# K and Q tiles in turns with their norms behind each, all conv taps on VectorE, value halves in separate banks, function tables loaded by hand

## The chip, the cores and the metric

The kernel runs on all 8 cores of one Trainium2 chip, in one launch. Each core computes 128 of the 1024 positions, and no core talks to another: what a core needs of its neighbours' work it computes again. The time is that of the slowest core, in microseconds of the device.

A core has these engines: TensorE (PE in the profile; its weight loads are PEld), VectorE (DVE), ScalarE (ACT), GpSimd (POOL) and SyncE (SP). SyncE here only issues transfers.

## The reference

Two layers over x of 1 x 1024 x 1024 in float32. The change lies in the mixer of the first layer:

```python
def conv_attn_mixer(h, w_in, conv_w, conv_b, conv_ln_g, conv_ln_b, qn_g, kn_g, rel_bias, w_out):
    z = h @ w_in
    a_lin, a_gate, q, k, v = jnp.split(
        z, [CONV_WIDTH, 2 * CONV_WIDTH, 2 * CONV_WIDTH + ATT_WIDTH,
            2 * CONV_WIDTH + 2 * ATT_WIDTH], axis=-1)
    a = a_lin * jax.nn.sigmoid(a_gate)
    a = causal_dwconv(a, conv_w, conv_b)
    a = jax.nn.silu(layer_norm(a, conv_ln_g, conv_ln_b))
    o = chunked_rel_attention(q, k, v, qn_g, kn_g, rel_bias)
    return jnp.concatenate([a, o], axis=-1) @ w_out
```

Each part (lin, gate, q, k, v) is 512 wide. The convolution has 31 taps for each of the 512 channels. The attention has 8 heads of 64; q and k are divided by their root mean square over each head's 64 values; a query sees its own chunk of 64 and the 8 chunks before it, with a bias by distance. Then come a ConvFFN (gate, up and down products with a hidden width of 2816), and as second layer a gated MLP with position mixing and another ConvFFN.

## The kernel before, in words

Each core works on a window of 832 columns (`WIN`; positions lie along the columns, features over the 128 partitions). It is split in 448 older columns (`OLD`) and 384 newer ones (`NEW`), as one PSUM bank holds 512. Keys and values are needed on the whole window, queries and the conv output only on the last 258 columns (`MIX`).

**Weights** stream in tiles of 128 x 1024, two to a transfer of 1 MB, which SyncE starts (`load`) into `raw`. ScalarE writes the high part `wh` of a tile (`split`, L1075), VectorE or GpSimd the low part `wl` (`low`, L1357 and L495). A product takes three passes in a reduced float32 format (`three`, `passes`, L613): high by high, low by high, high by low. The tiles of the mixer in order: 8 for lin and gate; 8 for keys and queries, the four K tiles and then the four Q tiles, a tile for a pair of heads; 4 for values, each of which is gone through for seven groups of 128 tokens (28 steps, numbered `g`); 8 for the output.

**K and Q stage.** After tile n VectorE reads its sum out of PSUM times the root of the first norm (`kq_raw`), ScalarE squares that (`kq_square`, L1143, output `sqk`), and TensorE sums the squares over each head by a product with `headsel`, whose eight columns stand for the eight heads (`key_sums`, L717, L718, L720). It does so one tile later, and adds up all K tiles in two banks and all Q tiles in a third, in eight rows. After the last one ScalarE makes the roots of all at once, by Ln and Exp (`kq_root`). In the V stage TensorE spreads them from eight rows to 128 in twelve pieces (`spread_roots`, L738, one behind each of steps g = 5 to 16), VectorE multiplies (`kq_norm`, L1442), ScalarE writes the high parts, VectorE the low parts.

**Convolution.** The 120 taps that follow the first of each channel block are spread over two engines. GpSimd does the 30 of block 0 in two instructions each (L536, L538); VectorE does the 90 of blocks 1 to 3 (`taps`, L1411): 14 beside each K tile, 4 beside each Q tile, 18 after them. TensorE then takes mean and variance (`conv_mean`, `conv_var`) at g = 17 and 21 of the V stage, and ScalarE applies Silu (L1206) in that stage.

**V stage.** The two halves of the value features use the same four banks, so the second half waits for the first to be copied out (`value_bank`). A small attention for the two first columns of `MIX` (`halo_scores`, `halo_turn`) stands at g = 20 and 25.

**Attention.** 16 units, one for each head pair, head and half of the queries. A unit s goes through scores (TensorE), maxima (VectorE), exponentials (ScalarE, L1213), division (VectorE, L1501), `turn` (TensorE, L835, transposes in five blocks), `p_left` and `p_right` (the copies out, ScalarE and VectorE), values (TensorE, L857) and `o_high` and `o_low` (ScalarE L1227, VectorE L1514). Each engine does its part for a different unit in a step of the loop over s, so that every step has scores(s), turn(s-2) and values(s-3).

The order on each engine is written out by hand in one block for each, with semaphores between them; no scheduler takes part.

## Time and profile before

| | |
|---|---|
| median of 2 runs | 693.38 us (692.84 to 693.92) |
| profiled execution | 692.97 us |
| its span on the slowest core (core 6) | 691.2 us |
| spans of the 8 cores | 680.6 to 691.2 us |
| busy on core 6: TensorE | 664.2 us, 96% |
| VectorE | 365.5 us, 53% |
| ScalarE | 294.3 us, 43% |
| GpSimd | 186.9 us, 27% |

The profile shows one execution. The span runs from a core's first instruction to its last, and the time of the execution contains the launch and the end too. On core 6 the K and Q stage lies at about 62 to 123 us, the V stage at 123 to 192 and the attention behind it, the first ConvFFN at some 257 to 452. The granted clock is given as a share of 2.4 GHz.

### The profile page before, as it was taken

Reading aid. Unit: us, or ns where it says so; the run is one execution under the profiler, and the core shown is the slowest. Engines: PE = TensorE matmul, PEld = TensorE weight load, DVE = VectorE, ACT = ScalarE, POOL = GpSimd, SP = SyncE. Lnnn points to the kernel's source line nnn. Section 1 sums busy time; section 2 is a strip of 40 time slices with the busy share of each in tenths; the row PEclk is TensorE's granted clock in tenths of the full one; section 3 lists DMA queues with packets and bytes.
Section 4 is the critical chain, followed back from the end, with each engine's and each line's share of the span. In section 5 each row is a group of like instructions: output and inputs, shape, how many; then the busy total and the mean of one; then the engine's idle time right before and its main releaser. Section 6 shows DMA issues by size and latency. Waiting matters only on the chain.

```text
span 691.2 us, 11485 instructions; the slowest of 8 cores (680.6 to 691.2 us)
## 1 busy us (share of the span) xinstructions
PE 664.2 (96%) x4645; PEld 602.3 (87%) x4645; DVE 365.5 (53%) x698; ACT 294.3 (43%) x491; POOL 186.9 (27%) x204
## 2 busy tenths in 40 slices
PE   3889998999989999999999999989999999999998
PEld 3779876878978899999999999978899998878885
DVE  3695999744246746865555555583433202332232
ACT  5746112332554537755555555578241114111111
POOL 1659993000000015444444443342100010000000
PEclk9878887888879999999999999999999999999999
DMA  8824112402023255455555549933477895989840
GB/s 243 280 93 152 62 61 68 154 0 81 1 83 109 68 170 187 174 193 187 189 193 191 191 169 330 320 122 133 172 265 246 283 296 191 302 293 314 287 143 31
DMA packets 21668, 121.43 MB, mean 176 GB/s; under 512 B 2272, under 2 KB 5600, under 8 KB 8432
## 3 DMA queue, kind: packets, MB, share of 16 engines
q1 hardware_dynamic: 21616, 120.70, 51.2%
q8 instruction: 37, 0.61, 0.4%
q14 instruction: 15, 0.12, 0.1%
HBM read 120.17 MB, written 0.52 MB: 175 GB/s over the span
## 4 chain that ended last, share of the span: by engine, by line
PE 82%; DVE 11%; ACT 2%; issue 2%; DMA 2%; POOL 1%; SPq 0%; DVEq 0%; POOLq 0%; ACTq 0%
PE ps L613 47%; PE ps L642 16%; PE ps L926 5%; DVE acc L1411 5%; PE ps L1057 4%; PE ps L857 3%; DVE wl L1357 2%; PE ps L835 2%; PE ps L738 2%; DMA raw<-wstream 2%; PE ps L1028 1%; POOL ssum L526 1%; ACT wh L1075 1%; DVE hlA L1382 1%; DVE hhA L1380 1%
## 5 line engine op out<-in xcount | busy, mean ns | idle before, releaser
L613 PE MATMUL ps<-hx,wh 128*128 128x258 f32 (+1 forms) x704 | 126.7, 282 | 0.0
L1075 ACT ACTIVATE wh<-raw 128x1024 fp32r<-128x1024 f32 x110 | 115.3, 1053 | 26.2 <-PE ps L613 18.5
L1357 DVE TENSOR_TENSOR wl<-raw,wh 128x1024 fp32r<-128x1024 f32 x83 | 109.2, 1318 | 29.9 <-ACT wh L1075 29.7
L613 PEld LDWEIGHTS ps<-hx,wh 128*128 128x128 f32 x704 | 108.2, 189 | 0.1
L613 PE MATMUL ps<-hx,wl 128*128 128x258 f32 (+1 forms) x352 | 98.7, 280 | 0.0
L495 POOL TENSOR_TENSOR wl<-raw,wh 128x1024 fp32r<-128x1024 f32 x27 | 65.8, 2436 | 119.2 <-ACT wh L1075 119.2
L642 PEld LDWEIGHTS ps<-hf,ring 128*128 128x128 f32 x704 | 81.6, 191 | 6.8 <-issue 6.7
L642 PE MATMUL ps<-hf,ring 128*128 128x130 f32 (+1 forms) x704 | 82.3, 275 | 0.0
L1291 ACT ACTIVATE tC<-tG,par 128x256 f32<-128x256 f32 (+1 forms) x44 | 24.1, 547 | 115.2 <-DVE tG L1576 115.2
L1576 DVE TENSOR_TENSOR tG<-ps,rstdN 128x258 f32<-128x258 f32 (+1 forms) x44 | 15.8, 359 | 97.4 <-PE ps L642 56.3
L613 PEld LDWEIGHTS ps<-hx,wl 128*128 128x128 f32 x352 | 66.7, 189 | 0.0
L613 PE MATMUL ps<-hhB,wh 128*128 128x288 f32 (+2 forms) x128 | 45.5, 355 | 15.8 <-DVE hlB L1374 9.5
L613 PE MATMUL ps<-hidh,wh 128*128 128x256 f32 x176 | 48.8, 277 | 0.8 <-DVE hidl L1569 0.8
L1411 DVE SCALAR_TENSOR_TENSOR acc<-a,par,acc 128x258 f32<-128x258 f32 x90 | 49.3, 618 | 0.0
L613 PE MATMUL ps<-hidl,wh 128*128 128x256 f32 x176 | 48.7, 277 | 0.0
L613 PE MATMUL ps<-hidh,wl 128*128 128x256 f32 x176 | 48.6, 276 | 0.0
L613 PEld LDWEIGHTS ps<-hhB,wh 128*128 128x128 f32 x128 | 29.9, 234 | 20.3 <-issue 12.1
L613 PE MATMUL ps<-hhB,wl 128*128 128x288 f32 (+2 forms) x128 | 44.3, 346 | 0.0
L613 PE MATMUL ps<-hlB,wh 128*128 128x288 f32 (+2 forms) x128 | 44.2, 345 | 0.0
L613 PE MATMUL ps<-wh,hx 128*128 128x512 f32 x128 | 40.9, 397 | 1.0 <-DVE hx L1533 1.0
L578 POOL TENSOR_TENSOR ssum<-ssum,sq 128x258 f32<-128x258 f32 (+2 forms) x21 | 14.7, 699 | 88.9 <-ACT sq L1347 79.3
L1580 DVE SCALAR_TENSOR_TENSOR tC<-tG,par,tC 128x256 f32<-128x256 f32 (+1 forms) x44 | 21.8, 496 | 26.5 <-ACT tC L1291 26.5
(224 smaller groups left out, 1395.2 us busy)
## 6 DMA issues: line engine op xcount, KB each, us to landing
raw<-wstream SPq DMA_DIRECT2D x68, 1024.0 KB, 5.9
ring<-wstream SPq DMA_DIRECT2D x28, 1024.0 KB, 9.8
ringd<-wstream SPq DMA_DIRECT2D x7, 1024.0 KB, 7.3
bm<-bias SPq DMA_DIRECT2D x16, 320.0 KB, 2.8
xold<-xw SPq DMA_DIRECT2D x2, 896.0 KB, 17.1
xnew<-xw SPq DMA_DIRECT2D x4, 384.0 KB, 8.1
x<-xw SPq DMA_DIRECT2D x8, 129.0 KB, 3.3
raw<-wstream SPq DMA_DIRECT2D x2, 512.0 KB, 8.2
```

The costliest lines, as they stand in the source:

```text
L495: pool.tensor_tensor(wl[:, t % NW, :], raw[:, t // 2 % ND, t % 2 * 1024:(t % 2 + 1) * 1024], wh[:, t % NW, :].bitcast(F32), ALU.subtract). ...
L613: mm = pe.matmul(out, a_, b_, start=first and i == 0, stop=last and i == 2)
L642: mm = pe.matmul(out, native(n)[:, half * 1024 + k * P:half * 1024 + (k + 1) * P], hf[:, k, c0:], start=k == 0, stop=k == KB - 1)
L857: mm = pe.matmul(o[:, c0:c0 + P + h], vf[:, 1 + own + b, f], pt[own][:, b, c0:c0 + P + h], start=b == 0, stop=b == blocks - 1)
L926: mm = pe.matmul(bank(4 + i), hidf[:, b % 2, :], down_tiles(b // 2)[:, b % 2 * 1024 + i * HALF:b % 2 * 1024 + (i + 1) * HALF], start=False ...
L1057: mm = pe.matmul(bank(m % 2, 0, OWN + 2), native(8 + m)[:, b * P:(b + 1) * P], u[:, b, :], start=b == 0, stop=b == GB - 1)
L1075: act.activation(wh[:, t % NW, :], raw[:, t // 2 % ND, t % 2 * 1024:(t % 2 + 1) * 1024], ACT.Copy).then_inc(w_hi, 1)
L1291: act.activation(tC[:, b % 2, 0:up_n], tG[:, b % 2, 2:2 + up_n], ACT.Identity, scale=col(dw + 2), bias=col(dw + 3)).then_inc(g_tap2, 1)
L1357: dve.tensor_tensor(wl[:, t % NW, :], raw[:, t // 2 % ND, t % 2 * 1024:(t % 2 + 1) * 1024], wh[:, t % NW, :].bitcast(F32), ALU.subtract).t ...
L1411: dve.scalar_tensor_tensor(out=acc[:, m, :], in0=a[:, m, k:k + MIX], scalar=col(C_CONVW + m * TAPS + k), in1=acc[:, m, :], op0=ALU.mult, o ...
L1576: dve.tensor_tensor(G, bank(b % 2, 0, gate_n), rstdN[:, g0:MIX], ALU.mult).then_inc(g_out, 1)
L1580: dve.scalar_tensor_tensor(out=C, in0=tG[:, b % 2, 1:1 + up_n], scalar=col(dw + 1), in1=C, op0=ALU.mult, op1=ALU.add).then_inc(g_tap1, 1)
```

## The change

- K and Q tiles alternate: K0, Q0, K1, Q1 and so on. The order of the tiles in the weight stream follows.
- The sums over heads (`head_sums`) are made with `heads`, a matrix of 128 x 128 with two blocks of ones, so that they stand in all 128 rows. `spread_roots` goes. Each tile has its own root (`kq_root(n)`, Ln and Exp on 128 rows), its norm (`kq_norm(n)`), its high part (`kq_high(n)`) and its low part (`kq_low(n)`), which stand behind it in the K and Q stage.
- VectorE does all 120 taps: 8 ahead of the stage, 14 a pair in small groups, 56 in the V stage. GpSimd does none.
- The two value halves use banks 0 to 3 and 4 to 7. The halo scores, halo transposes, conv mean and conv variance stand at g = 16, 20, 22 and 26, and the scores of unit 0 at g = 24.
- Silu moves from the V stage to step 5 of the attention, between two table loads. The multiplies ahead of it stand in steps 1 and 2. One weight split and three low parts move into the attention (ScalarE at step 2, VectorE at steps 3, 5 and 7).
- Every table of ScalarE is loaded by hand; one set (`ROOTS`) serves Ln and Exp.
- SyncE loads one weight pair after the bias transfers instead of before them.

The core of the diff:

```diff
...
-VB = CB - 1
-DVE_TAPS = VB * (TAPS - 1)
-
-ROOTS_AT, MEAN_AT, VAR_AT = 5, 17, 21
-
-HALO_AT, HALO_TURN_AT = 20, 25
+DVE_TAPS = CB * (TAPS - 1)
+
+HALO_AT, HALO_TURN_AT, MEAN_AT, SCORE_AT, VAR_AT = 16, 20, 22, 24, 26
 
...
-TAPS_BESIDE = [14] * NPAIR + [4] * NPAIR
+FIRST_TAPS = 8
+
+TAPS_BESIDE = (2, 2, 4, 2, 4)
+
+TAPS_IN_V = (8, 4, 28, 8, 8)
+
+assert FIRST_TAPS + NPAIR * sum(TAPS_BESIDE) + sum(TAPS_IN_V) == DVE_TAPS
...
-            pool.wait_ge(const, 9)
-            pool.wait_ge(par_in, 16)
-            pool.wait_ge(cv_first, 1)
-            pool.wait_ge(glu, 1)
-            for k in range(1, TAPS):
-                if k > 1:
-                    pool.wait_ge(cvp_tap, k - 1)
-                pool.tensor_scalar(ptmp[:], a[:, 0, k:k + MIX], col(C_CONVW + k), None, ALU.mult).then_inc(cvp_prod, 1)
-                pool.wait_ge(cvp_prod, k)
-                pool.tensor_tensor(acc[:, 0, :], acc[:, 0, :], ptmp[:], ALU.add).then_inc(cvp_tap, 1)
...
-            def key_sums(n):
+            def head_sums(n):
 
                 pe.wait_ge(k_sq, n + 1)
-                if n == 0:
+                if n:
+                    pe.wait_ge(k_ln, n)
+                else:
                     pe.wait_ge(rc_in, 1)
-                p = n % NPAIR
-                first, last = p == 0, p == NPAIR - 1
-                if n < NPAIR:
-                    pe.matmul(bank(6, 0, OLD)[0:NH], headsel[:, p, :], sqk[:, n % 2, 0:OLD], start=first, stop=last)
-                    mm = pe.matmul(bank(7, 0, NEW)[0:NH], headsel[:, p, :], sqk[:, n % 2, OLD:WIN], start=first, stop=last)
-                else:
-                    mm = pe.matmul(bank(5, 0, MIX)[0:NH], headsel[:, p, :], sqk[:, n % 2, 0:MIX], start=first, stop=last)
+                if n % 2:
+                    mm = pe.matmul(bank(6, 0, MIX), heads[:], sqk[:, 1, 0:MIX], start=True, stop=True)
+                else:
+                    pe.matmul(bank(6, 0, OLD), heads[:], sqk[:, 0, 0:OLD], start=True, stop=True)
+                    mm = pe.matmul(bank(7, 0, NEW), heads[:], sqk[:, 0, OLD:WIN], start=True, stop=True)
                 mm.then_inc(k_sum, 1)
...
-            def spread_roots(j):
-                p, c0, c1, raw_ = root_piece(j)
-                pe.wait_ge(k_exp, 1)
-                if j >= 4:
-
-                    pe.wait_ge(k_norm, j - 3)
-                pe.matmul(bank(4 + j % 4, 0, c1 - c0), selhead[0:NH, p, :], rk[0:NH, c0:c1], start=True, stop=True).then_inc(k_cast, 1)
...
             def conv_mean():
 
-                pe.wait_ge(k_norm, 9)
+                pe.wait_ge(h_max, 1)
                 pe.wait_ge(cv_tap, DVE_TAPS)
...
-                    if q == 2 and i % 2 == 0:
-
-                        pe.wait_ge(v_out, min(i + 2, VT))
+                    if i == 0 and q == 0:
+
+                        pe.wait_ge(k_raw, 2 * NPAIR - 1)
+                    if i == 0 and q == 2:
+
+                        pe.wait_ge(k_raw, 2 * NPAIR)
+                        pe.wait_ge(k_ln, 2 * NPAIR)
                     for kk in range(4):
-                        mm = three(bank(i // 2, i % 2 * 256, i % 2 * 256 + 256), h, W, (ALLP, 4 * (q % 2) + kk, c),
+                        mm = three(bank(4 * (q // 2) + i // 2, i % 2 * 256, i % 2 * 256 + 256), h, W, (ALLP, 4 * (q % 2) + kk, c),
...
                     if g == 0:
-                        key_sums(2 * NPAIR - 1)
-                    if ROOTS_AT <= g < ROOTS_AT + 3 * NPAIR:
-                        spread_roots(g - ROOTS_AT)
+                        head_sums(2 * NPAIR - 1)
+                    if g == HALO_AT:
+                        halo_scores()
+                    if g == HALO_TURN_AT:
+                        halo_turn()
                     if g == MEAN_AT:
                         conv_mean()
-                    if g == HALO_AT:
-                        halo_scores()
+                    if g == SCORE_AT:
+                        scores(0)
                     if g == VAR_AT:
                         conv_var()
-                    if g == HALO_TURN_AT:
-                        halo_turn()
...
-                if m == 2:
-                    act.wait_ge(st_sum, 2)
-                    root(rstdB[:, 0:OLD], bank(6, 0, OLD), 1.0 / D, (st_ln, 2), st_exp)
+            act.preload_act_table_set(ROOTS)
+            act.wait_ge(st_sum, 2)
+            root(rstdB[:, 0:OLD], bank(6, 0, OLD), 1.0 / D, (st_ln, 2), st_exp)
...
-            for n in range(2 * NPAIR):
-                split(T_KQ + n + AHEAD)
-                kq_square(n)
-
-            def kq_root():
-                act.wait_ge(k_sum, 2 * NPAIR)
-                for b, c0, c1 in ((6, 0, OLD), (7, OLD, WIN), (5, WIN, WIN + MIX)):
-                    act.activation(rk[0:NH, c0:c1], bank(b, 0, c1 - c0)[0:NH], ACT.Ln, scale=1.0 / HD, bias=epsc[0:NH, 0:1]).then_inc(k_ln, 1)
-                act.wait_ge(k_ln, 3)
-                act.activation(rk[0:NH, :], rk[0:NH, :], ACT.Exp, scale=-0.5).then_inc(k_exp, 1)
+            def kq_root(n):
+
+                act.wait_ge(k_sum, n + 1)
+                if n >= 2:
+                    act.wait_ge(k_norm, n - 1)
+                if n % 2:
+                    c = slice(WIN, WIN + MIX)
+                    act.activation(rk[:, c], bank(6, 0, MIX), ACT.Ln, scale=1.0 / HD, bias=epsc[:, 0:1]).then_inc(k_ln, 1)
+                else:
+                    c = slice(0, WIN)
+                    act.activation(rk[:, 0:OLD], bank(6, 0, OLD), ACT.Ln, scale=1.0 / HD, bias=epsc[:, 0:1]).then_inc(k_part, 1)
+                    act.activation(rk[:, OLD:WIN], bank(7, 0, NEW), ACT.Ln, scale=1.0 / HD, bias=epsc[:, 0:1]).then_inc(k_ln, 1)
+                    act.wait_ge(k_part, n // 2 + 1)
+                act.wait_ge(k_ln, n + 1)
+                act.activation(rk[:, c], rk[:, c], ACT.Exp, scale=-0.5).then_inc(k_exp, 1)
...
+            for p in range(NPAIR):
+                split(T_KQ + 2 * p + AHEAD)
+                kq_square(2 * p)
+                if p:
+                    kq_root(2 * p - 1)
+                    kq_high(2 * p - 1)
+                kq_square(2 * p + 1)
+                kq_root(2 * p)
+                split(T_KQ + 2 * p + 1 + AHEAD)
+                kq_high(2 * p)
 
...
+            kq_root(2 * NPAIR - 1)
+            kq_high(2 * NPAIR - 1)
+            split(T_V + AHEAD)
+            for j in range(4):
+                value_bank(0, j)
+            split(T_V + 1 + AHEAD)
+            act.wait_ge(h_max, 1)
+            act.activation(hprob[0:2 * NH, :], hprob[0:2 * NH, :], ACT.Exp, scale=-1.0, bias=negmax[0:2 * NH, 3:4],
+                           accum_out=rsum[0:2 * NH, 3:4]).then_inc(h_exp, 1)
...
+            split(T_V + 2 + AHEAD)
+            value_bank(1, 0)
+            for m in range(CB):
+                act.wait_ge(ln_cent, m + 1)
+                act.activation(lnsq[:, m, :], acc[:, m, :], ACT.Square).then_inc(ln_sq, 1)
+            value_bank(1, 1)
+            exponentials(0)
+            value_bank(1, 2)
+            act.wait_ge(ln_var, 1)
+            root(rsc[:], bank(3, 0, MIX), 1.0 / CONVW, (ln_ln, 1), ln_exp)
+            value_bank(1, 3)
+            for s in range(1, 4 * NPAIR + 4):
                 if 2 <= s < 4 * NPAIR + 2:
                     p_left(s - 2)
                 if s < 4 * NPAIR:
                     exponentials(s)
+                if s == 2:
+                    split(T_V + 3 + AHEAD)
+                if s == 5:
+                    act.preload_act_table_set(SILU)
+                    for m in range(CB):
+                        silu(m)
+                    act.preload_act_table_set(ROOTS)
...
+            def kq_norm(n):
+                dve.wait_ge(k_exp, n + 1)
+                src, w = key_or_query(n)
+                roots = rk[:, WIN:WIN + MIX] if n % 2 else rk[:, 0:WIN]
+                dve.scalar_tensor_tensor(out=src, in0=src, scalar=qgs[:, 0:1] if n % 2 else col(C_KG), in1=roots, op0=ALU.mult, op1=ALU.mult).then_inc(k_norm, 1)
+
...
+            taps(FIRST_TAPS)
             dve.wait_ge(st_exp, 2)
-            done = 0
-            for n in range(2 * NPAIR):
-                low(T_KQ + n + AHEAD)
-                kq_raw(n)
-                taps(done, done + TAPS_BESIDE[n])
-                done += TAPS_BESIDE[n]
-            low(T_V + AHEAD)
-            taps(done, DVE_TAPS)
-
...
             dve.wait_ge(qg_ready, 1)
             for p in range(NPAIR):
...
+                low(T_KQ + 2 * p + AHEAD)
+                kq_raw(2 * p)
+                taps(TAPS_BESIDE[0])
+                if p:
+                    kq_norm(2 * p - 1)
+                taps(TAPS_BESIDE[1])
+                kq_raw(2 * p + 1)
+                if p:
+                    kq_low(2 * p - 1)
+                taps(TAPS_BESIDE[2])
+                kq_norm(2 * p)
+                low(T_KQ + 2 * p + 1 + AHEAD)
+                taps(TAPS_BESIDE[3])
+                kq_low(2 * p)
+                taps(TAPS_BESIDE[4])
+            taps(TAPS_IN_V[0])
+            kq_norm(2 * NPAIR - 1)
+            taps(TAPS_IN_V[1])
+            kq_low(2 * NPAIR - 1)
+            low(T_V + AHEAD)
+            taps(TAPS_IN_V[2])
+            taps(TAPS_IN_V[3])
...
+
+            def conv_root(m):
+                dve.wait_ge(ln_exp, 1)
+                dve.wait_ge(ln_sq, m + 1)
+                dve.tensor_tensor(acc[:, m, :], acc[:, m, :], rsc[:], ALU.mult).then_inc(ln_mul, 1)
...
+                if s in (1, 2):
+                    conv_root(2 * s - 2)
+                    conv_root(2 * s - 1)
...
+                if s in (3, 5, 7):
+                    low(T_V + (s - 1) // 2 + AHEAD)
...
```

How the instructions stand on the engines, at three places. Rows name the line, the operation, output and inputs.

VectorE in the K and Q stage, around the last K tile and the first two Q tiles, before (`wl` is the low part of a weight tile, L1411 a tap, `kraw` and `qraw` the reads):

```order
L1411 SCALAR_TENSOR_TENSOR acc<-a,par,acc 128x258 x14
L1357 TENSOR_TENSOR wl<-raw,wh 128x1024
L1421 TENSOR_TENSOR kraw_97<-ps,rstdB 128x448
L1422 TENSOR_TENSOR kraw_97<-ps,rstdB 128x384
L1411 SCALAR_TENSOR_TENSOR acc<-a,par,acc 128x258 x14
L1357 TENSOR_TENSOR wl<-raw,wh 128x1024
L1424 TENSOR_TENSOR qraw<-ps,rstdB 128x258
L1411 SCALAR_TENSOR_TENSOR acc<-a,par,acc 128x258 x4
```

And now, the second pair:

```order
L1353 TENSOR_TENSOR wl<-raw,wh 128x1024
L1418 TENSOR_TENSOR kraw_94<-ps,rstdB 128x448
L1419 TENSOR_TENSOR kraw_94<-ps,rstdB 128x384
L1409 SCALAR_TENSOR_TENSOR acc<-a,par,acc 128x258 x2
L1425 SCALAR_TENSOR_TENSOR qraw<-qraw,qgs,rk 128x258
L1409 SCALAR_TENSOR_TENSOR acc<-a,par,acc 128x258 x2
L1415 TENSOR_TENSOR qraw<-ps,rstdB 128x258
L1431 TENSOR_TENSOR ql<-qraw,qh 128x258
L1409 SCALAR_TENSOR_TENSOR acc<-a,par,acc 128x258 x4
L1425 SCALAR_TENSOR_TENSOR kraw_94<-kraw_94,par,rk 128x832
L1353 TENSOR_TENSOR wl<-raw,wh 128x1024
L1409 SCALAR_TENSOR_TENSOR acc<-a,par,acc 128x258 x2
```

The 14 taps in one block have become groups of 2 to 4, and the norms and low parts of keys and queries (L1425, L1431, L1433) have come in between.

ScalarE at the same places, before (`sqk` is a square):

```order
L1143 ACTIVATE sqk<-kraw_96 128x832
L1075 ACTIVATE wh<-raw 128x1024
L1143 ACTIVATE sqk<-kraw_97 128x832
L1075 ACTIVATE wh<-raw 128x1024
L1143 ACTIVATE sqk<-qraw 128x258
L1075 ACTIVATE wh<-raw 128x1024
```

And now:

```order
L1147 ACTIVATE kh_85<-kraw_93 128x832
L1053 ACTIVATE wh<-raw 128x1024
L1123 ACTIVATE sqk<-kraw_94 128x832
L1132 ACTIVATE rk<-ps,epsc 128x258
L1139 ACTIVATE rk<-rk 128x258
L1145 ACTIVATE qh<-qraw 128x258
L1123 ACTIVATE sqk<-qraw 128x258
L1135 ACTIVATE rk<-ps,epsc 128x448
L1136 ACTIVATE rk<-ps,epsc 128x384
L1139 ACTIVATE rk<-rk 128x832
L1053 ACTIVATE wh<-raw 128x1024
L1147 ACTIVATE kh_86<-kraw_94 128x832
```

Between two squares stand now the root of the tile before (into `rk`) and its high part.

TensorE in the V stage, at step g = 5, before (L613 is a value product, L738 a spread):

```order
L613 MATMUL ps<-wh,hlB 128x256
L613 MATMUL ps<-wh,hhB 128x256
L613 MATMUL ps<-wl,hhB 128x256
L613 MATMUL ps<-wh,hlB 128x256
L738 MATMUL ps<-rk,selhead 128x448
L613 MATMUL ps<-wh,hhB 128x256
```

And now, the end of step g = 0 and the first row of the next:

```order
L594 MATMUL ps<-wh,hlA 128x256
L594 MATMUL ps<-wh,hhA 128x256
L594 MATMUL ps<-wl,hhA 128x256
L594 MATMUL ps<-wh,hlA 128x256
L698 MATMUL ps<-sqk,heads 128x258
L594 MATMUL ps<-wh,hhA 128x256
```

The last sum over heads (L698) is the only foreign instruction between value products here; the twelve rows of L738 are gone.

ScalarE in the attention, before (L1213 exponentials, L1222 `p_left`, L1227 the high part of an output):

```order
L1213 ACTIVATE prob,rsum<-prob,negmax 128x640
L1227 ACTIVATE ath<-ps 64x130
L1222 ACTIVATE pt_76<-ps 128x384
L1213 ACTIVATE prob,rsum<-prob,negmax 128x640
L1227 ACTIVATE ath<-ps 64x128
L1222 ACTIVATE pt_75<-ps 128x3x128
```

And now, around step 5:

```order
L1186 ACTIVATE pt_75<-ps 128x384
L1177 ACTIVATE prob,rsum<-prob,negmax 128x640
L1225 ACT_TABLE_LOAD
L1173 ACTIVATE acc<-acc,par 128x258 x4
L1228 ACT_TABLE_LOAD
L1191 ACTIVATE ath<-ps 64x128
L1186 ACTIVATE pt_74<-ps 128x3x128
```

Two table loads and the four Silus (L1173) stand between exponentials and the copy of a head's output.

## Rows read from the trace of the kernel before

**Rows 1.** Spans of the cores, with TensorE's mean granted clock.

```profile
...
core 2: 683.7 us, clock 0.980
...
core 6: 691.2 us, clock 0.947
core 7: 689.0 us, clock 0.950
...
```

**Rows 2.** Busy time (and instructions) by stretch on core 6, with granted clock.

```profile
core 6: us, PE busy (x) PEld busy (x) DVE busy (x) ACT busy (x) POOL busy (x), PEclk, DMA share, GB/s
62.00:123.00 61.00, 57.57 (x280) 47.90 (x278) 57.65 (x92) 14.30 (x19) 44.47 (x50) 0.80 0.23 81
123.00:192.00 69.00, 69.00 (x412) 56.87 (x411) 29.87 (x59) 29.24 (x49) 0.64 (x4) 0.82 0.15 50
192.00:205.00 13.00, 10.99 (x53) 9.28 (x52) 6.13 (x17) 5.84 (x14) 0.39 (x2) 0.74 0.31 102
257.00:452.00 195.00, 195.00 (x1652) 193.99 (x1651) 120.03 (x191) 112.43 (x155) 86.02 (x78) 1.00 0.60 212
115.00:120.00 5.00, 5.00 (x26) 4.33 (x26) 4.83 (x11) 2.27 (x4) 0.00 (x0) 0.62 0.52 203
```

**Rows 3.** The same for the K/Q stage and V stage on core 0.

```profile
62.00:123.00 61.00, 51.34 (x271) 41.56 (x270) 58.30 (x94) 14.83 (x20) 44.99 (x50) 0.92 0.23 79
123.00:184.00 61.00, 61.00 (x412) 51.03 (x413) 29.61 (x58) 29.31 (x50) 0.64 (x4) 1.00 0.17 59
```

**Rows 4.** TensorE's waits on core 6: us in total, times, longest.

```profile
...
PE ps L720 <- ACT sqk L1143: 3.4, 1, 3.4
...
PE ps L835 <- DVE prob L1501: 1.9, 1, 1.9
...
PE ps L613 <- DVE hidl L1569: 0.8, 1, 0.8
...
```

**Rows 5.** Chain of waits on core 6, 122 to 142 us: start, us, what.

```profile
...
125.08 0.63 PE ps L720 x2
125.71 8.21 PE ps L613 x60
133.93 1.13 PE ps L738 x2
135.06 1.82 PE ps L613 x12
136.87 1.00 PE ps L738 x2
...
139.70 0.74 PE ps L738 x2
...
```

**Rows 6.** TensorE in order of time, core 6: start, us, instruction, count.

```profile
64.27 0.50 PE L613 MATMUL ps<-hhA,wh 128*128 128x448 f32 x1
...
74.71 1.08 PE L717 MATMUL ps<-sqk,headsel 128*8 128x448 f32 x2
...
76.51 0.52 PE L613 MATMUL ps<-hhA,wh 128*128 128x448 f32 x1
...
211.70 1.28 PE L857 MATMUL ps<-pt,vf 128*128 128x128 f32 x10
...
```

**Rows 7.** VectorE in order of time, core 6: two blocks of taps.

```profile
68.53 8.57 DVE L1411 SCALAR_TENSOR_TENSOR acc<-a,par,acc 128x258 f32<-128x258 f32 x14
...
125.75 7.25 DVE L1411 SCALAR_TENSOR_TENSOR acc<-a,par,acc 128x258 f32<-128x258 f32 x18
```

**Rows 8.** ScalarE in order of time, core 6.

```profile
187.14 1.28 ACT L1206 ACT_TABLE_LOAD   x1
188.44 2.08 ACT L1206 ACTIVATE acc<-acc,par 128x258 f32<-128x258 f32 x4
...
209.71 0.26 ACT L1227 ACTIVATE ath<-ps 64x128 fp32r<-64x128 f32 x1
```

**Rows 9.** Chain of waits on core 0, 122 to 142 us.

```profile
...
125.13 7.39 PE ps L613 x60
132.52 0.94 PE ps L738 x2
...
```

More of the change, by code:

```diff
@@ L13 @@
+import itertools
 from contextlib import ExitStack
@@ L1401, in _, with taps @@
                 dve.tensor_tensor(a[:, m, :], tl[:], tg[:], ALU.mult).then_inc(glu, 1)
-            def taps(n0, n1):
-                for n in range(n0, n1):
-                    k, m = n // VB + 1, n % VB + 1
-                    if n < VB:
+            tap = itertools.count()
+            def taps(count):
+                for n in itertools.islice(tap, count):
+                    k, m = n // CB + 1, n % CB
+                    if n < CB:
                         dve.wait_ge(cv_first, m + 1)
```

221 lines of the change are left out of this document (88 added, 133 removed).

## The prediction

> **What bounds the kernel now.** I read the spans of the cores first. The time is that of the slowest core, and the cores don't differ by their work but by TensorE's granted clock: core 6 took 691.2 us at 0.947 and core 7 689.0, while core 2, the slowest of the others, took 683.7 at 0.980 [rows 1]. The 1.8 us between core 6's span and the 692.97 us of its run is launch and end, which the change leaves alone; the median of the runs shown is 693.38, 0.4 above. Next the busy time by stretch [rows 2]: on core 6 TensorE is busy 57.57 of 61 us in the K/Q stage and in all 69 us of the V stage, at a clock of 0.80 to 0.82, between its two levels, then at 1.00 in the first ConvFFN. Core 0 has the same V work at 1.00 in 61 us [rows 3]. So on the core that sets the time TensorE is nearly always the bound, and only three things pay there: less TensorE work, fewer of its waits, fewer stretches of low clock. Its waits [rows 4]: 3.4 us for a square of ScalarE, reached because VectorE's 14 taps a tile ran ahead of the K/Q reads; 1.9 us for the first softmax; 0.8 us for the first FFN hidden tile. Core 0, whose TensorE is faster, has it idle for 9.7 us of the K/Q stage [rows 3]. The chain of waits [rows 5] runs through TensorE alone in the V stage.
>
> **The change, part by part, on core 6.**
>
> *The twelve spreads go.* Each pair's roots were spread by three fp32 matmuls between value tiles: 1.13, 1.00 and 0.74 us [rows 5], 2.87 a pair, 11.5 us for four. Each also broke a run of value tiles: 1.82 us for a tile that stands alone, 8.21/5 = 1.64 in a run [rows 5], so 12 x 0.18 = 2.2 more. Nothing hides either, as TensorE is busy all along: **-13.7**.
>
> *The head sums get wider.* They now have a stationary operand of 128 columns instead of 8, so that the sums come out already spread. Same moving columns, same count. Today a K sum of 448 + 384 columns takes 76.51 - 74.71 = 1.80 us [rows 6] and a Q sum 0.63 [rows 5]; the spreads, with 128 output rows but a contraction of 8, took 2.13 and 0.74. I take the second price, the nearest with 128 columns: 4 x 0.33 + 4 x 0.11 = **+1.8**, with 0 as the other end.
>
> *The K/Q waits go.* Four K tiles in a row need 14 taps each of VectorE, 8.57 us, or 0.61 a tap; once GpSimd's own taps had ended, 18 took 7.25, 0.40 each [rows 7]. The change takes GpSimd's taps away and gives VectorE 120 instead of 90, which at 0.40 is 48 us, what the 56 at 0.61 and 34 at 0.40 take now. In a pair VectorE has 14 taps (5.6); two weight splits and the raw reads (4.2: a fourth of the 57.65 busy us of the stage [rows 2] less its 72 taps, 34.3 + 6.4); two norms and two low parts (2.6, an estimate by width from the tap): 12.4. TensorE has 10.4 for K (64.27 to 74.71 [rows 6]), some 3.4 for Q (as many matmuls of 258 columns as K has of 384 and again of 448) and 2.9 for sums: 16.7. So TensorE sets the pace and the 3.4 us go. The half-clock stretch behind that wait also goes: 0.62 over 115 to 120 us [rows 2] against 0.81 cost 5 x (0.81-0.62)/0.81 = 1.2. Together **-4.6**. New waits stand in the chain sum, Ln, Exp, norm: the root of Q is held behind the next K tile (its sum is queued there on TensorE), and VectorE waits some 1 us in each pair for it, with 4 us to spare. The K sum needs the square and the Ln of the Q before, about 2.4 us after the K tile ends, and TensorE reaches it after 0.74 + 3.4 = 4.1, so no wait on this core. Only at the first pair is there one: root, first tap, weight split and eight taps stand ahead of the first raw read, which I put 0.9 us late, between 0 and today's 3.4: **+0.9**.
>
> *V banks, taps in the V stage.* From the last K read VectorE has 62 taps (25 us) and some 11 us of norms, splits and waits before the halo maximum; TensorE has 0.7 + 3.4 + 2.1 of K/Q work, 17 value tiles (28), a sum and the halo scores (some 4.5), 39 us, before it asks for that. Then come 8 taps (3.2), with 4 value tiles (6.6 us) until the transposes. Cost 0, hidden by value tiles; it returns if a tap costs 0.61 (rival 3).
>
> *The head of the attention.* Today 5.2 us pass from the last value tile to the first transposes (191.5 to 196.6), with a table load of 1.28 and one exponential in them. After, scores and exponential of unit 0 lie in the V stage and the load is gone, but two pairs of the conv norm's multiplies come between (0.7), and 0.9 us of scores moves ahead: **-0.6** net.
>
> *Silu moves into the attention.* Today its 2.08 us and a load [rows 8] stand in the V stage, where ScalarE is idle more than half the time. Now at unit 5 ScalarE does a load, four Silus and a load, 1.28 + 2.08 + 1.28 = 4.64 us [rows 8], ahead of the copy of the head outputs. Queued behind: that copy, which started at 209.71 and took 0.26 [rows 8], VectorE's low part behind it, about as short, and TensorE's values of unit 3, which wait for it and started at 211.70 [rows 6]. 209.71 + 4.64 + 0.26 + 0.3 = 214.9, so TensorE stands 3.2 us. Today's shorter wait of 1.9 us was followed by a mean clock of 0.74 over 13 us [rows 2], at most 3.4 us lost; I take 1.0 for the clock here. **+4.2**, from 0 (if that wait found slack) to 6.6. The Trainium skill, "ScalarE: Activation LUTs", section "What ACT_TABLE_LOAD costs", adds a drain of some 1.38 us to each load; by it the stall would be 6.0 instead of 3.2 and the sum 684. The row speaks against it: the load began at 187.14 and Silu at 188.44, 1.30 later [rows 8].
>
> *Three weight splits* move to units 3, 5 and 7 on VectorE, 1.14 us each with about 0.8 free in a unit: **+0.5**. *Tables by hand in the FFN*: Ln and Exp each had a load of 1.28 ahead, now one set serves both; TensorE waited only 0.8 there [rows 4]: **-0.8**, the rest is behind its tiles. SyncE loads one weight pair after the bias units instead of before; that pair is needed ten us or more later: 0.
>
> Sum: -13.7 + 1.8 - 4.6 + 0.9 - 0.6 + 4.2 + 0.5 - 0.8 = **-12.3**. 692.97 - 12.3 = 680.7; I say **681** us.
>
> **Rivals.**
>
> 1. *The clock lets go (670 us).* Core 6 ran the K/Q and V stages at about 0.81, core 7 by its mean clock likewise [rows 1], core 0 its V stage at 1.00 [rows 2, 3]. If the new run has no such stretch, core 2's 683.7 counts: spreads 11.5 x 0.94/1.13 + 2.2 x 7.39/8.21 = 11.6 [rows 5, 9], idle K/Q time and the low clock in it 9.7 + 1.2 [rows 3], wider sums +1.5, first wait +2, the rest as above, -0.6 + 4.2 + 0.5 - 0.8: -15.7, and 1.8 around it, 670. For it: a shorter stage. Against it: both unprofiled runs agree with the profiled one within 1.1 us, so the stretch comes each time. Chance 0.17.
>
> 2. *The low clock holds on (slower).* TensorE gets denser on every core, and the low clock ended on core 6 just when the other cores had reached their pauses. If it held through the attention, 50 us of TensorE work would take 8.21/7.39 = 1.11 times as long [rows 5, 9]: 686. If it held through the first ConvFFN too, 260 us x 0.11 = 29: 710. It decides from 12.3/0.11 = 110 us of more such stretch. Against it: core 6 is densest in that ConvFFN and runs at 1.00 there [rows 2]. Chances 0.08 and 0.05. The Trainium skill, "TensorE: Matmul & The Clock Gate", section "Seeing it yourself", tells of a peak-current limit that takes a whole die to 13/16 once three of its cores run dense matmuls. By that rule all cores would stand at 0.81 whenever dense; here two of the chip's eight did, and core 6 not in the densest stage [rows 2].
>
> 3. *The taps don't get cheaper (690).* If 0.61 us came from the order and not from GpSimd, the 62 taps before the halo maximum take 13 us more, of which some 3 are spare: 10 us late. Against it: the taps fell to 0.40 just after GpSimd's last, with the same instruction. Here the change doesn't do what it says for VectorE. Chance 0.07.
>
> 4. *The Silu stall is hidden (677).* If the output copy finds slack that I don't see, 4.2 us come back. Chance 0.10.
>
> **How the numbers follow.** The forecast of 681, with 677 to 685 from its own bounds, has 0.53. Of it I put 0.20 below 679.5, which is 2% under the median; 2% is about what a measurement of this kernel can tell from no change. Faster by over 2%: 0.20 + 0.17 + 0.09 = 0.46. Slower by over 2%: 0.05. Within: 0.49. The range of 669 to 687 leaves out the 710, some of rival 3 and the ends.
>
> **What would show it.** In the new profile: no spread lines and value tiles in runs at 1.64 on core 6; its K/Q stage without the 3.4 us wait; V beginning near 121 and ending near 177 there; head sums at 2.1 and 0.74; taps at 0.40; at attention unit 5 a table load, Silu, table load, and behind it a wait of TensorE's values for VectorE of about 3 us. I am wrong if the conv mean or halo turn wait on VectorE, if TensorE waits in each K/Q pair, or if the 0.81 stretch changes its length or its cores.

## The result, and the profile after

The changed kernel takes 684.88 us (median of 11 runs), the kernel before 690.8 (10 runs): the ratio is 0.988, with a 95% interval of 0.982 to 0.993. The forecast was 681. Here and below a median is over all executions, while a ratio leaves out those that the chip's slower state lengthened (one each of the first two variants, at 755 and 744 us, among them).

Single executions of both kernels scatter by some 10 us. In 9 of 12 of the changed kernel two or four cores end at a mean clock of 0.93 to 0.95, as cores 6 and 7 do in [rows 1]; on core 6 the trace shows about 0.81 from 62 to 192 us of its span [rows 2]. Where no core does so, the changed kernel took 674 to 680 us and the kernel before 685 to 691. The profiled execution below is one without it: 679.18 us.

"Half clock" below is a granted clock of 0.5, the lower of TensorE's two levels (1.2 of 2.4 GHz). A core is called undisturbed where it has no stretch at 0.81.

Spans and clocks, which answer to [rows 1]:

```profile
core 0: 666.9 us, clock 0.989
core 1: 677.5 us, clock 0.970
core 2: 667.6 us, clock 0.989
...
core 4: 674.6 us, clock 0.972
```

Six cores are 11 to 14 us shorter than core 0 of the kernel before (681.3); core 1 and core 4 are only 4 and 7 us shorter. The next view shows why: busy time by stretch on core 0 and then on core 1 (columns as in [rows 2]). The first three rows are the K and Q stage, the V stage and the attention of core 0, and the last is the attention of core 1.

```profile
51.00:110.00 59.00, 56.64 (x325) 51.87 (x324) 49.73 (x93) 31.23 (x47) 0.00 (x0) 1.00 0.31 109
110.00:163.00 53.00, 51.11 (x405) 48.41 (x404) 37.92 (x92) 19.54 (x40) 2.39 (x5) 1.00 0.14 48
163.00:223.00 60.00, 56.06 (x371) 50.20 (x371) 36.36 (x98) 29.53 (x70) 1.89 (x7) 0.89 0.32 100
```

```profile
164.00:234.00 70.00, 67.64 (x373) 60.28 (x372) 36.66 (x98) 29.68 (x71) 1.70 (x7) 0.73 0.29 87
```

Core 1 does the same work in 70 us at 0.73 for which core 0 takes 60 at 0.89. In the kernel before this was core 0's stretch:

```profile
188.00:241.00 53.00, 52.64 (x372) 47.29 (x373) 32.83 (x94) 24.17 (x65) 1.66 (x7) 0.97 0.31 93
```

TensorE's waits on core 0, against [rows 4]:

```profile
PE ps L835 <- ACT pt L1186: 3.4, 1, 3.4
PE ps L813 <- DVE prob L1504: 2.4, 2, 1.9
...
PE ps L700 <- ACT sqk L1123: 1.5, 1, 1.5
...
PE ps L594 <- DVE hidl L1577: 0.7, 1, 0.7
```

And what stands behind the first of them: ScalarE in attention step 5, then VectorE and TensorE (the line L1191 is the copy of a head's output, as L1227 in [rows 8]; L1517 its low part; L835 the values).

```profile
174.08 0.82 ACT L1177 ACTIVATE prob<-prob,negmax 128x640 f32<-128x640 f32 x1
...
175.00 1.28 ACT L1225 ACT_TABLE_LOAD   x1
176.30 2.08 ACT L1173 ACTIVATE acc<-acc,par 128x258 f32<-128x258 f32 x4
178.40 1.28 ACT L1228 ACT_TABLE_LOAD   x1
179.69 0.27 ACT L1191 ACTIVATE ath<-ps 64x128 fp32r<-64x128 f32 x1
```

```profile
180.00 0.28 DVE L1517 TENSOR_TENSOR atl<-ps,ath 64x128 fp32r<-64x128 f32 x1 [5.17 <-ACT ath L1191]
```

```profile
176.28 0.77 PE L813 MATMUL ps<-ident,prob 128*128 128x128 f32 x5
180.43 2.47 PE L835 MATMUL ps<-pt,vf 128*128 128x128 f32 x10 [3.38 <-ACT pt L1186]
```

The waits row names `pt`, but that copy, begun at 179.87, is the one for the next unit; the value products need the low part of output 1. VectorE had been idle for 5.17 us before it, because its high part stands behind the second table load. This is the chain that the prediction gave, with 3.38 us for its 3.2 (3.4 on seven cores, 2.4 on core 1).

The V stage is clean, as [rows 5, 9] were not: the chain of waits on core 0 runs through value tiles without a spread.

```profile
112.10 0.67 PE ps L698 x2
112.78 31.55 PE ps L594 x264
144.33 0.38 PE ps L744 x5
```

The stages of core 0, from TensorE's instructions in order of time (first K product; first value product; first transposes of the attention; last values; end), beside the sum that the prediction made for an undisturbed core:

| stage | before | after | moved | predicted |
|---|---|---|---|---|
| up to the first K product | 51.9 | 50.9 | -1.0 | 0 |
| K and Q | 71.0 | 59.3 | -11.7 | -7.4 |
| V, to the first transposes | 65.5 | 52.7 | -12.8 | -12.2 |
| attention | 52.6 | 60.3 | +7.7 | +4.7 |
| behind it | 440.3 | 443.7 | +3.4 | -0.8 |
| span | 681.3 | 666.9 | -14.4 | -15.7 |

So on core 0 the total came out near the sum because terms that were off in both directions made up for each other: K and Q against the attention and what lies behind it. The slowest core is set by the clock in the attention. The experiments take these up. The 1.0 us of the first row is what the cores differ by among themselves there, and its cause stays open.

### The profile page after: what moved, and what is told of

Read it like the earlier page. It is cut to its first block, busy times and chain, and to the rows that moved or that the text cites. A ratio compares the mean times of both kernels' runs of the same rounds, so it can differ in the third digit from the quotient of the medians.

```text
span 677.5 us, 11393 instructions; the slowest of 8 cores (666.9 to 677.5 us)
## 1 busy us (share of the span) xinstructions
PE 646.3 (95%) x4621; PEld 597.8 (88%) x4621; DVE 362.9 (54%) x724; ACT 286.9 (42%) x494; POOL 130.4 (19%) x136
## 4 chain that ended last, share of the span: by engine, by line
PE 88%; DVE 4%; ACT 3%; DMA 2%; issue 2%; POOL 1%; SPq 0%; DVEq 0%; POOLq 0%; ACTq 0%
PE ps L594 52%; PE ps L623 16%; PE ps L904 6%; PE ps L1035 4%; PE ps L835 4%; PE ps L813 2%; DMA raw<-wstream 2%; DVE wl L1353 1%; ACT wh L1053 1%; PE ps L1006 1%; DVE hhA L1376 1%; POOL ssum L520 1%; DVE hlA L1378 1%; PE ps L700 0%; PE ps L832 0%
## 5 line engine op out<-in xcount | busy, mean ns | idle before, releaser
L594 PE MATMUL ps<-hhB,wh 128*128 128x288 f32 (+2 forms) x128 | 41.9, 328 | 19.4 <-DVE hlB L1370 11.7
L594 PEld LDWEIGHTS ps<-hhB,wh 128*128 128x128 f32 x128 | 25.6, 200 | 21.6 <-issue 11.7
L594 PE MATMUL ps<-hhB,wl 128*128 128x288 f32 (+2 forms) x128 | 40.4, 316 | 0.0
L594 PE MATMUL ps<-hlB,wh 128*128 128x288 f32 (+2 forms) x128 | 40.4, 316 | 0.0
L594 PEld LDWEIGHTS ps<-hidh,wh 128*128 128x128 f32 x176 | 33.0, 188 | 0.9 <-DVE wl L1353 0.9
```

Of the source, the lines that this page charges most:

```text
L594: mm = pe.matmul(out, a_, b_, start=first and i == 0, stop=last and i == 2)
```

## Experiments

Spans of the cores are from the profiled execution of each. "Attention" is the time from the first transposes to the last values. Times are medians; ratios are against runs of the kernel before on the same chip.

### The Silu block: who is held, and what the clock does

Four kernels. First, the output copy ahead of the block:

```diff
+                if s >= 4:
+                    o_high(s - 4)
                 if s == 5:
                     act.preload_act_table_set(SILU)
...
-                if s >= 4:
-                    o_high(s - 4)
```

> The changed kernel with one move: in step 5 of the attention ScalarE copies the head output before its table load, Silus and table load, not behind them. Theory A (the block holds that copy, and the wait of TensorE sets off the half clock after it): the wait of 3.4 us at the values of unit 3 shrinks to 0 to 1.5 us, the half clock behind it from the 10 us or more of the changed kernel to 7 us or less on most cores, and undisturbed cores end 4 to 8 us earlier, near 660. Rival B (the half clock comes by itself, because TensorE reaches the attention after a denser stretch): the wait goes but the 10 to 20 us at half clock stay, and cores gain 2 to 3 us. Rival C (the wait only moves to the next unit, whose left copy and exponential stand behind the block): no change, 667 on undisturbed cores.

Measured: 673.48 us, ratio 0.980 (0.976 to 0.983). The wait of 3.4 is gone, two waits of 1.2 and 0.7 us take its place on seven cores, at the transposes of unit 5 and the values of unit 4; half clock in the attention is still 13.6 to 23.9 us, and the attention takes 59.4 to 63.1 us. The cores end at 666.3 to 671.4, not near 660. Theory A holds only in part, and C in part: the wait moves on, at half its size.

Second, the copies between the two loads (they need no table of their own), in step 5:

```diff
+                if s == 5:
+                    silu(0)
+                    silu(1)
+                    p_left(4)
+                    o_high(2)
+                    silu(2)
+                    silu(3)
+                    act.preload_act_table_set(ROOTS)
```

with `o_high(1)` behind the first load, and both copies left out of step 6.

> The changed kernel with the copies of step 5 and 6 (head outputs 1 and 2, the left copy of unit 4) put between the two table loads, among the four Silus. Theory A: no wait of TensorE over 1 us is left between units 1 and 8, so no half clock beyond the 3.4 us behind the first transposes, and undisturbed cores end 7 to 10 us earlier than in the changed kernel, near 658 to 660. Rival B: 10 to 20 us at half clock stay behind unit 4, gain 3 us. Rival C: the two loads and the Silus cannot be hidden in any order, since ScalarE lacks the time; the wait is then 2 us or more at a later unit.

Measured: 668.81 us, ratio 0.972 (0.969 to 0.976). No wait over 0.6 us is left behind the first transposes, the attention takes 54.4 to 57.2 us, with 3.4 to 10.2 us at half clock. ScalarE on core 2 (L1191 the copies of head outputs, L1186 the left copy, L1173 Silu):

```profile
176.35 1.28 ACT L1225 ACT_TABLE_LOAD   x1
177.65 0.27 ACT L1191 ACTIVATE ath<-ps 64x128 fp32r<-64x128 f32 x1
...
178.81 0.48 ACT L1186 ACTIVATE pt<-ps 128x384 f32<-128x384 f32 x1
...
180.72 1.28 ACT L1235 ACT_TABLE_LOAD   x1
```

The two loads and the Silus can be hidden; rivals B and C fall. The cores end at 662.3 to 666.2, where 658 to 660 was expected: part of the gap is the 3 us behind the attention that "128 bytes" below explains.

Third, the bound: Silu left out.

```diff
-                act.activation(acc[:, m, :], acc[:, m, :], ACT.Silu, scale=col(C_LNG + m), bias=col(C_LNB + m)).then_inc(ln_act, 1)
+                act.activation(acc[:, m, :], acc[:, m, :], ACT.Identity, scale=col(C_LNG + m), bias=col(C_LNB + m)).then_inc(ln_act, 1)
...
-                    act.preload_act_table_set(SILU)
...
-                    act.preload_act_table_set(ROOTS)
```

> The changed kernel with the conv module's Silu left out (an Identity with the same scale and offset stands in its place) and without the two table loads around it. Upper bound for what the block costs. Theory A: the wait at unit 3 is under 1 us, the half clock in the attention falls back to the 3 to 10 us of the kernel before, and the attention from first transpose to last value product takes 49 to 52 us as before, instead of 57 to 66: undisturbed cores end near 659. Rival B: the attention still takes 55 us or more. If the three low parts moved into the attention were what costs, also 55 us or more.

Measured: 667.92 us, ratio 0.971 (0.967 to 0.975); attention 54.3 to 59.1 us. The interleaved order gives back all that the block costs: 668.81 against 667.92, within each other's intervals. The attention stays at 54.3 at least, where 49 to 52 was expected and the kernel before had 52.6. Those 1.7 us may be the moved low parts and multiplies; only two of the low parts were tried by themselves (0.9 us, next section).

Fourth, the wait told apart from the clock. The changed kernel keeps its block, and TensorE gets something to do while it waits:

```diff
+                if s == 0:
+                    pe.wait_ge(v_out, VT + 4)
+                    for _ in range(4):
+                        pe.matmul(bank(4, 0, MIX), ones[:], liveB[:], start=True, stop=True)
                 pe.wait_ge(p_norm, s + 1)
...
+                if s == 3:
+                    pe.wait_ge(sc_max, 6)
+                    for _ in range(8):
+                        pe.matmul(PS[1][:, 0:MIX], ones[:], liveB[:], start=True, stop=True)
```

> The changed kernel itself, its Silu block where the change put it, with matmuls of no use in both idle stretches of TensorE's attention: four ahead of the first transposes (1.9 us idle) and eight ahead of the values of unit 3 (3.4 us idle). It tells the wait apart from the half clock behind it. Theory A: the values of unit 3 start as late as before, but no core shows half clock in the attention, which takes 56 to 57 us on every core instead of 60 to 70; the cores end at 662 to 665, the time is 664 to 667. If the half clock comes from something else in the block than TensorE's standing idle, it stays, with 60 to 70 us. If dense work pulled the clock down elsewhere in exchange, the part behind the attention would take more than 444 us.

Measured: 665.92 us, ratio 0.963 (0.954 to 0.972), or 0.967 against the three executions of the kernel before that had no core near 0.95. The attention takes 55.9 us on all eight cores, none of them with any half clock in it. Its stretch on core 0, and TensorE there:

```profile
164.00:220.00 56.00, 55.07 (x389) 48.95 (x390) 36.26 (x98) 29.91 (x71) 2.08 (x7) 1.00 0.34 108
```

```profile
176.59 3.65 PE L825 MATMUL ps<-liveB,ones 128*128 128x258 f32 x16
180.13 1.35 PE L843 MATMUL ps<-pt,vf 128*128 128x128 f32 x10
```

The values of unit 3 start 16.2 us behind the first transposes (163.91), hardly sooner than the 17.5 of the changed kernel, where a piece of half clock lies in between. The delay is still there; the clock of 0.5 that followed it is not. So the block's wait costs 3.4 us, and the half clock behind the two waits of the attention 4.2 to 14.2 us a core (60.1 to 70.1 against 55.9), 7 in the median. Why it differs so much between cores that run the same program stays open.

### The clock without the block

On top of the interleaved order: 128 bytes put back (next section), two of the three low parts moved into VectorE's idle time ahead of the first maxima, and then the four matmuls of no use ahead of the first transposes.

```diff
-                if s in (3, 5, 7):
-                    low(T_V + (s - 1) // 2 + AHEAD)
+                if s == 5:
+                    low(T_V + 3 + AHEAD)
...
+            low(T_V + 1 + AHEAD)
+            low(T_V + 2 + AHEAD)
```

> The variant before with two of the three low parts moved out of the attention, into VectorE's idle time ahead of the first maxima. If the low parts cost what I put on them (0.5 us in all), the attention takes 53.5 to 54 us on cores with 3.4 us at half clock, against 54.4 to 54.6 now, near 665. If VectorE's own slack covers them, 54.4 stays. If they delay the first maxima, the wait of 1.9 us ahead of the first transposes grows.

Measured: 667.37 us, ratio 0.968 (0.961 to 0.974). On cores with 3.4 us at half clock the attention takes 53.5 to 53.7 us instead of 54.4 to 54.6, so those two low parts cost 0.9. The kernel's time hides that, as its slowest core has 17.1 us at half clock; over the cores it is 3.4 to 17.1 us.

The filler is the first part of the last diff above, four matmuls ahead of the first transposes.

> The variant with interleaved copies, gap and early low parts, with four matmuls of no use (their result is overwritten) ahead of the first transposes, where TensorE waits 1.9 us in every kernel so far. They take about 1.7 us, so TensorE has no idle stretch left between the V stage and the end of the attention. Theory A in its wider form (an idle stretch of TensorE sets off the half clock): the 3.4 to 17 us at half clock in the attention vanish on most cores, the attention takes 52 to 53 us there instead of 53.5 to 59, and the slowest core ends at 658 to 660: 2 to 5 us less. Rival B (the half clock comes by itself in dense work, or by chance): it stays at 3.4 to 17 us on the cores, and the time stays at 667.

> The same variant without the filler, beside it on the same chip: 667 us, half clock of 3.4 to 17 us in the attention of every core.

Measured on one chip: 660.92 us with the filler, ratio 0.960 (0.953 to 0.966), and 670.78 without it, ratio 0.966 (0.959 to 0.973). The second median is raised by two of its four executions, 675.20 and 676.30, in which two or four cores were at a mean clock of 0.95; the other two took 666.36 and 665.65, so the filler is worth some 5 us and not 10. Cores of the two, the one with the filler first:

```profile
core 0: 656.1 us, clock 1.000
...
core 3: 659.5 us, clock 0.995
...
core 5: 655.9 us, clock 0.995
```

```profile
core 0: 661.3 us, clock 0.989
...
core 4: 664.6 us, clock 0.976
core 5: 658.3 us, clock 0.992
```

and the attention of core 4 without it, and of core 0 with it:

```profile
165.00:224.00 59.00, 58.87 (x371) 52.49 (x372) 34.50 (x97) 29.78 (x70) 1.92 (x7) 0.86 0.34 103
```

```profile
163.00:216.00 53.00, 52.08 (x377) 46.28 (x376) 34.38 (x98) 29.86 (x72) 1.66 (x7) 1.00 0.39 115
```

With it the attention is 52.4 us on all eight cores, without it 53.6 to 59.0. The filler does nothing but take the place of 1.9 us of waiting:

```profile
161.33 2.01 PE L809 MATMUL ps<-liveB,ones 128*128 128x258 f32 x8
163.26 0.77 PE L819 MATMUL ps<-ident,prob 128*128 128x128 f32 x5
```

This is the fastest version tried, and it beats both kernels.

### 128 bytes

The part behind the attention lost 3.3 us on every core, though the change hardly touches it. In it TensorE is busy throughout and does fewer matmuls in the same time (x behind its busy time). The same 180 us of the first ConvFFN in the changed kernel (core 0), and in it with one line added (core 5; core 0 had 1534); the kernel before does 1538 there on core 0 (264 to 444 us of its span):

```profile
246.00:426.00 180.00, 180.00 (x1511) 179.90 (x1510) 105.74 (x172) 97.34 (x131) 77.56 (x71) 1.00 0.60 210
```

```profile
246.00:426.00 180.00, 180.00 (x1537) 179.94 (x1536) 107.46 (x175) 99.20 (x135) 77.73 (x71) 1.00 0.62 213
```

The line:

```diff
+        place("gap", [P, NPAIR * NH])
         liveB = place("liveB", [P, MIX])
```

It stands where `headsel` stood, whose removal had moved all later SBUF tensors down by 128 bytes per partition.

> The interleaved variant with 128 unused bytes per partition put back where the matrix of eight columns stood, so that hidden, hx and what lies behind them have their old places in SBUF. Theory F (the 3.3 us that the part behind the attention lost, 440.5 to 443.8 us on every core, come from the moved places: the products of the hidden tiles went from 0.114 to 0.117 to 0.119 us each): that part takes 440.5 us again and the products 0.114, so the kernel gains 3 us over the interleaved variant, near 665.5. Rival G (the tables loaded by hand or the later weight load cause it): it stays at 443.8.

> The changed kernel with nothing but the 128 unused bytes put back. Theory F: behind the attention every core takes 440.5 to 441 us instead of 443.7, and K and Q stage, V stage and attention keep their times within 0.7 us. Rival G: 443.7 stays.

Measured: 667.25 us for the first (665.5 was expected; one core had 17.1 us at half clock), ratio 0.969 (0.964 to 0.974), with 440.5 to 441.0 us behind the attention on all cores instead of 443.6 to 444.1. The changed kernel with the line took 677.37 us (2 runs, no ratio), with 440.5 to 441.0 behind the attention too, and its attention at 60.5 to 70.1 as without. Theory F holds, G falls. From start to start a product of a hidden tile takes 0.114 us at the old place and 0.117 to 0.119 at the new one. Why the place of an operand matters was not tried. The V stage goes the other way, 50.7 us from the last sum to the transposes instead of 50.1.

> The changed kernel once more, beside the others of this group on one chip. By theory A (each core's attention holds a wait of 3.4 us and 14 to 37 us at half clock behind it) the spans are 667 to 678 us again and the time is set by whichever core has most half clock; without a core at 0.81 it should come out at 675 to 680.

Measured beside them: 678.76 us, ratio 0.984 (0.976 to 0.992), half clock 13.7 to 37.5 us, as expected.

### GpSimd's taps

In the kernel before, GpSimd's 30 taps left out (channel block 0 is then unfinished), all else as it was:

```diff
-            for k in range(1, TAPS):
-                if k > 1:
-                    pool.wait_ge(cvp_tap, k - 1)
...
-                pe.wait_ge(cvp_tap, TAPS - 1)
```

> The kernel before with GpSimd's 30 conv taps of channel block 0 left out, VectorE's 90 as they were. Theory D (GpSimd's taps slow VectorE and that is what let TensorE wait in the K and Q stage): a tap on VectorE takes 0.40 us in all of the K and Q stage instead of 0.61, the low part of a weight tile 1.2 instead of up to 2.1, TensorE's waits for the squares (6.1 + 3.6 us on core 0, 3.4 on core 6) fall under 1 us in all, and undisturbed cores end 8 to 10 us earlier, near 673. Rival E (14 taps in one block ahead of each read are the cause, whoever else works): taps stay near 0.6 and the waits stay.

Measured: 674.31 us, ratio 0.981 (0.978 to 0.985). VectorE's block of 14 taps beside the first K tile takes 5.65 us where [rows 7] has 8.57, and the K and Q stage has no wait for a square. TensorE is busy in all 58 us of it, at full clock, where [rows 3] has it idle for 9.7 at 0.92:

```profile
67.53 5.65 DVE L1398 SCALAR_TENSOR_TENSOR acc<-a,par,acc 128x258 f32<-128x258 f32 x14
```

```profile
52.00:110.00 58.00, 58.00 (x326) 49.20 (x324) 47.33 (x97) 22.04 (x28) 0.00 (x0) 1.00 0.29 100
```

K and Q take 58.1 us on core 0, 12.9 less. Theory D holds, E falls. Second, all 120 taps on VectorE in the old order:

```diff
-TAPS_BESIDE = [14] * NPAIR + [4] * NPAIR
+TAPS_BESIDE = [20] * NPAIR + [6] * NPAIR
```

GpSimd's taps are left out as above, and VectorE takes channel block 0 too.

> The kernel before with one part of the change alone: VectorE does all 120 taps (20 beside each K tile, 6 beside each Q tile, 16 after) and GpSimd none. Theory D (GpSimd's taps made VectorE's dearer): taps at 0.40 us, K and Q stage 58 to 60 us against 71 before, and the V stage unchanged but for at most 3 us of waits for norms; undisturbed cores near 670 to 672, so that this part alone gives as much as the whole change or more. Rival E: the added 30 taps cost 12 us of VectorE, and the stage stays above 68 us.

Measured: 682.76 us, ratio 0.992 (0.988 to 0.995), where I had expected 670 to 672 on the cores; they are at 675 to 679. Taps are at 0.40 us, but K and Q take 65.7 us on core 1, with waits for squares again:

```profile
PE ps L708 <- ACT sqk L1130: 4.9, 2, 4.3
...
PE ps L705 <- ACT sqk L1130: 1.6, 1, 1.6
```

Twenty taps beside a K tile are 8.0 us; with the low part and the reads VectorE then lags behind TensorE, which the alternating order avoids (59.3 us with as many taps in all). So the two parts need each other: taking the taps from GpSimd is worth 12.9 us, and the thirty extra on VectorE cost 7.6 of it in the old order. In the changed kernel the stage is 1.2 us longer than without them, which holds its other differences too (the norms, the new sums, the first wait).

## Why the prediction was right, and where it was wrong

The forecast was 12.3 us less, or 1.8%; measured was 1.2% less (0.7 to 1.8), with a median of 684.88 us at the upper end of the 677 to 685 that the sum allowed, and within 2% of the kernel before. That it is inside is in part luck. Which executions have the 0.81 stretch moves the median. The nine that have it, the case that the sum was made for, took 683.4 to 692.9, 685.17 in the middle, 4 above the 681; none of them left a trace, so where the 4 us lie stays open. In the traced execution several terms that were off made up for each other.

**The profiled execution as a base.** The sum was made on core 6 at 0.81. That stretch belongs to an execution, not to the kernel: "both unprofiled runs agree with the profiled one within 1.1 us, so the stretch comes each time" was wrong in its conclusion, and the last of the prediction's signs of being wrong, that the stretch changes its cores, did come. Its other two did not: the conv mean and the halo transposes did not wait, and TensorE waited in the first pair alone. Rival 1, that the stretch lets go, held for the profiled execution, and its sum of -15.7 is the one that the table tests. Such executions came to 674 to 680 and not to 670, because of the clock in the attention and the 3.3 us behind it. Rival 2 did not occur in the profiled execution: the first ConvFFN ran at 1.00 on all cores, and what half clock the attention had came from waits, not from dense work. Rival 4 fell, since the stall is there in full; rival 3 fell, see below.

**Spreads.** Right in kind and size: V stage with its head -12.8 for -12.2.

**Head sums, +1.8.** Wrong in sign. Two pairs of rows at the same clock, the narrow sum (in the kernel without GpSimd's taps) and the wide one, with the next two products behind each:

```profile
71.93 0.92 PE L705 MATMUL ps<-sqk,headsel 128*8 128x448 f32 x2
72.68 0.81 PE L706 MATMUL ps<-sqk,headsel 128*8 128x384 f32 x2
73.42 0.47 PE L601 MATMUL ps<-hhA,wh 128*128 128x448 f32 x1
73.73 0.36 PE L601 MATMUL ps<-hlA,wh 128*128 128x448 f32 x1
```

```profile
81.58 0.91 PE L700 MATMUL ps<-sqk,heads 128*128 128x448 f32 x2
82.33 0.81 PE L701 MATMUL ps<-sqk,heads 128*128 128x384 f32 x2
82.68 0.66 PE L594 MATMUL ps<-hhA,wh 128*128 128x448 f32 x1
83.18 0.36 PE L594 MATMUL ps<-hlA,wh 128*128 128x448 f32 x1
```

By the second product behind it the wide sum took 1.60 us, the narrow one 1.80. The matmuls themselves last the same, 0.91 and 0.92 us for 448 columns and 0.81 for 384, so here 128 output rows cost no more than 8. The spreads, whose price I took as nearest, had the 128 rows but a contraction of 8; why they took longer was not tried.

**The K and Q waits.** Right in cause (GpSimd slows the taps, as the run without its taps shows), too small in size on core 0, -11.7 for -7.4: half clock followed each of its two waits there, and by the difference of 12.9 us to the run without GpSimd's taps, less 9.7 of idle time, that was 3.2 us and not 1.2. The rest of the difference of 4.3 us lies in the sums and the first wait, which cost less than the 1.5 and 2 put for them. The taps came out at 0.40 as forecast: five in 2.08 us here.

```profile
61.94 2.08 DVE L1409 SCALAR_TENSOR_TENSOR acc<-a,par,acc 128x258 f32<-128x258 f32 x5 [1.40 <-ACT acc L1097]
```

The Trainium skill, "SBUF — State Buffer", section "SBUF: two separate sides", says that a VectorE instruction with two inputs in SBUF and a GpSimd instruction that reads SBUF take turns at one shared pair of ports, each for its whole length. A tap has two such inputs, and the trace agrees: with GpSimd at work single taps took up to 1.00 us, and without its taps 0.48 each (they overlap, so that one starts every 0.40). The first row is the kernel before on core 0 (shortest, median and longest in ns), the second the one without GpSimd's taps (busy us, then mean ns):

```profile
L1411 DVE SCALAR_TENSOR_TENSOR acc<-a,par,acc x90: 471/482/1000, 69.0 to 132.3; 128x258 f32<-128x258 f32 x90
...
L1398 DVE SCALAR_TENSOR_TENSOR acc<-a,par,acc 128x258 f32<-128x258 f32 x90 | 36.5, 479 | 0.0
```

**The first wait, +0.9.** It came at the first sum, 1.5 us on core 0 (2 was put there for such a core), 0.3 on core 1 and none on cores 3 and 4.

**Silu in the attention, +4.2.** The step that failed in size. Its 3.2 us of wait were 3.38. Its "I take 1.0 for the clock" was far too small: the half clock in the attention cost 7 us in the median and 14.2 on core 1, the slowest. Not all of that is the block's. The wait of 1.9 us, which the kernel before has too, cost 1.2 to 6.6 us by itself (53.6 to 59.0 us of attention without the filler against 52.4 with it), 3 in the median. That leaves, as an estimate, some 4 us for the block in the median and 8 on the worst core. I had taken the bound from one core and one stretch of the kernel before, 0.74 over 13 us; the spread over cores was to be seen there, 3.4 to 10.2 us at half clock behind the same wait of 1.9 us, and the time is that of the worst of eight.

**Low parts, +0.5:** two of the three cost 0.9. **Tables in the ConvFFN, -0.8:** it gave 0.1, as the wait for the hidden tile went from 0.8 [rows 4] to 0.7. **Left out of the sum:** the 3.3 us behind the attention, from moved SBUF places. **V banks and taps in the V stage, 0:** right, as TensorE does not wait there.

## What to carry to other kernels

Price a wait of TensorE with the half clock behind it: here 1.9 and 3.4 us of waiting together brought 4 to 14 us more, and matmuls of no use in those two places gave them back. Price it for the worst core and not for one. On ScalarE, put work that needs no table of its own between two table loads rather than behind them. When a tensor is removed from SBUF, compare an untouched stretch by its matmuls per us; and before GpSimd is given "free" work, see what it does to VectorE's instructions that read two SBUF tensors.

## What the runs showed of the hardware that was not expected

- A wait of TensorE of 1.9 us was followed by 3.4 to 17.1 us at half clock, differing from core to core with the same program; with the wait filled it was 0 on all eight cores.
- The same products of the hidden tiles took 0.114 or 0.117 to 0.119 us according to whether their tensors lay 128 bytes higher or lower in each partition; with what lies around them it was 3.1 us in the kernel.
- A sum of squares with 128 stationary columns was no dearer than one with 8, and 0.2 us cheaper by the second product behind it (one pair of rows).
- A table load took 1.28 us, and the next function began 1.30 us after the load had; nothing more was seen around it in three kernels.
